# A backbone kernel on 8 cores: one chunk's shift and scale summed on TensorE, and a new order of the head

### Which function is being tuned?

```python
m = jnp.split((silu_c @ w_mod[i] + b_mod[i])[:, None, :], N_MOD, axis=-1)
h = h + 0.5 * m[2] * swiglu(modulate(rms_norm(h), m[0], m[1]), w_ff_in[i, 0], w_ff_out[i, 0])

def modulate(h, shift, scale):
    return h * (1 + scale) + shift
```

### Which lines change?

TensorE sums shift and scale for chunk 0 alone (1 MB), with the weights held and silu(c) as a moving column, so that the sums leave as columns; chunk 1 goes to VectorE's dots. All squares of x are made by ScalarE, after its copies of silu(c). Sets 2 and 3 are loaded ahead of the blocks of chunks 2 and 3, and TensorE takes chunks 0 and 1 for steps 0 and 1 before chunk 2. ScalarE and VectorE split sets 5 and 6 earlier, a flush of h goes ahead of the last up set's split, the norm's sum of two halves moves into the bias of the square root, and filler products are added around the layer norm.

The host's layout of the unit, the order of freed buffers and some semaphores follow and are left out.

```diff
@@ -135,11 +134,9 @@
     HEAD = 4
-    DIRECT = 2
+    DIRECT = 1
     HEAD_DOTS = 2 * (KD - DIRECT)
-    HEAD_ADDS = 1 + KD - DIRECT
-    ACT_SQUARES = [0, 2, 4, 6, 7]
+    HEAD_ADDS = KD
     RING = 8
@@ -260,7 +257,8 @@
                 w_hi[b], w_lo[b] = sa(f"w_hi{b}", [P, 16, P], F32R), sa(f"w_lo{b}", [P, 16, P], F32R)
-            with nc.sbuf_tensor("mod_first_in_w", [P, KD, MU], F32) as first_unit:
+            with nc.sbuf_tensor("mod_first_in_w", [P, KD, 2 * P], F32) as first_unit, \
+                    nc.sbuf_tensor("blocks_in_w", [P, 2, D], F32) as blocks_in_w:
                 pass
@@ -338,10 +336,10 @@
         silu_row = tmp_a[0:1].rearrange("p a n -> p (a n)")
-        first_row = tmp_b[0:1, 1]
         head_sq = normed_in_a
         diag = tmp_b[:, 0].rearrange("p (t n) -> p t n", t=TC)
-        head_blocks = [b[:, 2 * m:2 * m + 2] for b, pairs in ((ring_blocks, 4), (blocks_in_p, 2)) for m in range(pairs)]
+        head_blocks = [b[:, 2 * m:2 * m + 2] for b, pairs in ((blocks_in_w, 1), (ring_blocks, 4), (blocks_in_p, 2))
+                       for m in range(pairs)]
@@ -607,7 +603,8 @@
                 if pair < RING // 2:
-                    sp.wait_ge(s_mod_mac, 2 * (pair + 1))
+                    sp.wait_ge(s_mod_mac, 2 * (pair + 2))
                 else:
@@ -646,15 +643,14 @@
                 sp.dma_start(h[:, 2 * n:2 * n + 2], x_chunks[:, 2 * n:2 * n + 2]).then_inc(s_x_in[n], 16)
-            for half in range(2):
-                rows = slice(4 * half, 4 * half + 4)
-                sp.dma_start(first_unit[:, rows], w_mod_first[:, rows]).then_inc(s_unit_in[half], 16)
+            sp.dma_start(first_unit[:], w_mod_first).then_inc(s_unit_in, 16)
             for ch in range(2):
                 first_rows(0, ch)
+            head_load(1)
+            load_set(2)
+            load_set(3)
             head_load(2)
             head_load(3)
-            load_set(2)
-            load_set(3)
             for ch in range(2):
@@ -766,7 +762,7 @@
-                act.wait_ge(s_mod, max(k, 1))
+                act.wait_ge(s_mod, k + 1)
                 act.activation(a_hi[:, k], normed_in_a[:, k], ACT.Identity, bias=mod[:, 0, k:k + 1],
@@ -818,27 +814,25 @@
             act.activation(silu_c[:], vecs[:, C_COL:C_COL + KD], ACT.Silu).then_inc(s_silu_c, 1)
-            for k in ACT_SQUARES:
+            for n in range(2):
+                act.wait_ge(s_spread, n + 1)
+                act.activation(silu_b[:, n * MU:(n + 1) * MU], ps[SPREAD_BANKS[n]][:], ACT.Copy).then_inc(s_silu_b, 1)
+            for k in range(KD):
                 act.wait_ge(s_x_in[k // 2], 16)
-                act.activation(head_sq[:, k], h[:, k], ACT.Square).then_inc(s_row_sq[0], 1)
+                act.activation(head_sq[:, k], h[:, k], ACT.Square).then_inc(s_row_sq, 1)
             act.wait_ge(s_const, 4)
...
                            scale=1.0 / D).then_inc(s_std, 1)
-            for n in range(2):
-                act.wait_ge(s_spread, n + 1)
-                act.activation(silu_b[:, n * MU:(n + 1) * MU], ps[SPREAD_BANKS[n]][:], ACT.Copy).then_inc(s_silu_b, 1)
             first_hi(0, 0)
             first_hi(0, 1)
-            act.wait_ge(s_first_row, 1)
-            act.activation(first_row, ps[FIRST_UNIT_BANK][0:1, :], ACT.Copy).then_inc(s_row_copy, 1)
             modulated(0)
+            weights_hi(2)
             modulated(1)
+            weights_hi(3)
             modulated(2)
-            weights_hi(2)
             modulated(3)
-            weights_hi(3)
             first_hi(1, 0)
@@ -849,15 +843,14 @@
             silu(0, 1)
-            for i in range(2):
-                if i == 1:
-                    silu(1, 0)
-                product_hi(i, 0)
-                if i == 1:
-                    silu(1, 1)
-                product_hi(i, 1)
+            product_hi(0, 0)
+            product_hi(0, 1)
+            silu(1, 0)
             weights_hi(5)
+            silu(1, 1)
+            product_hi(1, 0)
             weights_hi(6)
+            product_hi(1, 1)
             for i in range(2, PAIRED + 2, 2):
@@ -1001,7 +994,8 @@
                 act.wait_ge(s_total, r + 1)
-                act.activation(win_std[0:WIN], win_sum[0:WIN], ACT.Sqrt, bias=eps_col[0:WIN],
+                act.wait_ge(s_sums, 2 * r + 2)
+                act.activation(win_std[0:WIN], square_sums[0:WIN, 1:2], ACT.Sqrt, bias=win_sum[0:WIN],
                                scale=1.0 / D).then_inc(s_win_std, 1)
@@ -1189,20 +1183,13 @@
-            squares = [0, 0]
-            for k in range(KD):
-                if k not in ACT_SQUARES:
-                    dve.wait_ge(s_x_in[k // 2], 16)
-                    dve.tensor_tensor(head_sq[:, k], h[:, k], h[:, k], ALU.mult).then_inc(s_row_sq[1], 1)
-                by_dve = int(k not in ACT_SQUARES)
-                squares[by_dve] += 1
-                dve.wait_ge(s_row_sq[by_dve], squares[by_dve])
+            for k in range(1, KD):
+                dve.wait_ge(s_row_sq, k + 1)
                 if k >= 2:
...
                     dve.wait_ge(s_sq_sum, k - 1)
-                if k >= 1:
-                    dve.tensor_tensor(sq_sum[:], sq_sum[:] if k >= 2 else head_sq[:, 0], head_sq[:, k],
-                                      ALU.add).then_inc(s_sq_sum, 1)
+                dve.tensor_tensor(sq_sum[:], sq_sum[:] if k >= 2 else head_sq[:, 0], head_sq[:, k],
+                                  ALU.add).then_inc(s_sq_sum, 1)
             dve.wait_ge(s_vec_in, 16)
@@ -1220,22 +1207,26 @@
             first_lo(0, 0)
-            first_lo(0, 1)
-            normed(range(2, 4))
-            dve.wait_ge(s_silu_b, 2)
             dve.wait_ge(s_vec, 2)
             first_unit_columns()
+            first_lo(0, 1)
+            dve.wait_ge(s_silu_b, 2)
+            head_dot(1, 0)
+            head_dot(1, 1)
+            head_columns(1)
+            head_lo(0)
+            normed(range(2, 4))
+            weights_lo(2)
+            head_lo(1)
             normed(range(4, KD))
+            weights_lo(3)
             for k in (2, 3):
...
                 head_columns(k)
-                head_lo(k - 2)
             head_lo(2)
-            weights_lo(2)
+            first_lo(1, 0)
             head_lo(3)
-            weights_lo(3)
-            first_lo(1, 0)
             first_lo(1, 1)
@@ -1277,17 +1268,16 @@
             product_lo(0, 1)
-            ring_dots(2)
             gate_product(1, 0)
+            weights_lo(5)
             product_lo(1, 0)
-            ring_dots(2)
             gate_product(1, 1)
+            weights_lo(6)
             product_lo(1, 1)
+            ring_dots(4)
             mod_columns(FIRST_RING, FIRST_RING + 2 * UC)
...
             dve.tensor_scalar(half_gate[:, 0], mod[:, 0, 2 * KD:3 * KD], 0.5, None, ALU.mult).then_inc(s_gate, 1)
-            weights_lo(5)
-            weights_lo(6)
             ring_dots(HEAD_FILL)
@@ -1324,8 +1314,8 @@
             product_lo(NI - 2, 1)
+            flush_round(round_of(NI - 3), TAIL_FILL[3])
             weights_lo(SET_NO["up", NI - 1, 1])
-            flush_round(round_of(NI - 3), TAIL_FILL[3])
             weights_and_dots(("down", NI - 2), TAIL_FILL[4])
@@ -1492,8 +1482,8 @@
                 unit_lo_to(ahead)
-                dve.wait_ge(s_sums, 2 * r + 2)
-                dve.tensor_tensor(win_sum[0:WIN], square_sums[0:WIN, 0:1], square_sums[0:WIN, 1:2],
+                dve.wait_ge(s_sums, 2 * r + 1)
+                dve.tensor_scalar(win_sum[0:WIN], square_sums[0:WIN, 0:1], 1.0 / D, EPS, ALU.mult,
                                   ALU.add).then_inc(s_total, 1)
@@ -1657,12 +1647,11 @@
                           skip_group_check=True).then_inc(s_spread, 1)
-            def first_unit_sums(ks):
-                for k in ks:
-                    if k % 4 == 0:
-                        pe.wait_ge(s_unit_in[k // 4], 16)
-                    ins = pe.matmul(ps[FIRST_UNIT_BANK][:], silu_c[:, k:k + 1].to_broadcast([P, P]), first_unit[:, k],
-                                    start=k == 0, stop=k == KD - 1, skip_group_check=True)
+            def first_unit_sums(v):
+                for k in range(KD):
+                    ins = pe.matmul(ps[FIRST_UNIT_BANK][:, v:v + 1], first_unit[:, k, v * P:(v + 1) * P],
+                                    silu_c[:, k:k + 1], start=k == 0, stop=k == KD - 1, skip_group_check=True)
                 return ins
@@ -1672,26 +1661,21 @@
             keep_warm(12)
-            pe.wait_ge(s_silu_c, 1)
-            first_unit_sums(range(2))
             pe.wait_ge(s_sq_sum, KD - 1)
...
             ins.then_inc(s_tok, 1)
-            first_unit_sums(range(2, 3))
+            pe.wait_ge(s_silu_c, 1)
+            pe.wait_ge(s_unit_in, 16)
+            first_unit_sums(0)
             for t in range(TC):
...
             ins.then_inc(s_rstd_b, 1)
-            first_unit_sums(range(3, KD)).then_inc(s_first_row, 1)
-            pe.wait_ge(s_row_copy, 1)
-            for j in range(2 * DIRECT):
```

(43 more changed lines are left out.)

### What does the profiler show before the change?

How to read it: one execution, slowest core, us unless ns; L and a number is a source line. 1 busy time by engine, 2 the same in 40 slices (tenths; PEclk the granted TensorE clock), 3 DMA queues, 4 the chain that set the end, 5 groups by cost and what they waited for, 6 DMA issues and landing times.

```text
span 803.9 us, 9287 instructions; the slowest of 8 cores (795.5 to 803.9 us)
## 1 busy us (share of the span) xinstructions
PE 776.1 (97%) x3682; PEld 604.9 (75%) x3682; DVE 681.5 (85%) x790; ACT 401.3 (50%) x437; POOL 18.5 (2%) x25
## 2 busy tenths in 40 slices
PE   7889899999999999999999999999999999799997
PEld 4678788888888888878897667676776668658784
DVE  3876879879878988988899888888988889989994
ACT  4633412212321231322568777777777763369883
POOL 0000000000000000000340000000000000100000
PEclk9999999999999999999999999999999999999999
DMA  8999999997998997999629899999999984279992
GB/s 247 287 306 337 342 322 313 341 338 251 332 341 281 326 340 252 329 330 299 217 61 290 290 315 338 339 344 328 343 343 344 346 279 173 103 223 334 343 348 75
DMA packets 33804, 234.94 MB, mean 292 GB/s; under 512 B 3681, under 2 KB 3809, under 8 KB 6498
## 3 DMA queue, kind: packets, MB, share of 16 engines
q1 hardware_dynamic: 33616, 234.11, 87.1%
q10 hardware_dynamic: 146, 0.25, 0.1%
HBM read 234.09 MB, written 0.26 MB: 291 GB/s over the span
## 4 chain that ended last, share of the span: by engine, by line
PE 79%; DVE 8%; DMA 7%; SPq 3%; ACT 2%; issue 1%; POOL 0%; ACTq 0%; DVEq 0%
PE bank L1644 13%; PE bank L1645 13%; PE bank L1646 13%; PE bank L1996 6%; PE bank L2000 6%; PE bank L1997 6%; DMA blocks_in_p<-mod_blocks 4%; PE bank L1650 3%; PE bank L1652 3%; PE bank L1651 3%; DMA raw_unit<-units 3%; PE bank L2033 2%; PE bank L2034 2%; DVE w_lo L1135 1%; SPq L623 1%; DVE set_lo L1168 1%
## 5 line engine op out<-in xcount | busy, mean ns | idle before, releaser
L1168 DVE TENSOR_TENSOR set_lo<-raw_unit,set_hi 128x2048 fp32r<-128x2048 f32 x87 | 195.2, 2284 | 0.1
L812 ACT ACTIVATE set_hi<-raw_unit 128x2048 fp32r<-128x2048 f32 x87 | 165.0, 1912 | 29.3 <-PE bank L1652 15.5
L1139 DVE SCALAR_TENSOR_TENSOR ring_blocks<-ring_blocks,silu_b 128x1024 f32<-128x1024 f32 x136 | 161.4, 1219 | 4.5 <-DMA ring_blocks<-mod_blocks 4.4
L1644 PE MATMUL bank<-a_hi,w_hi 128*128 128x512 f32 x336 | 131.4, 391 | 2.2 <-DVE a_lo L1189 2.2
L1646 PE MATMUL bank<-a_lo,w_hi 128*128 128x512 f32 x336 | 131.4, 391 | 0.0
L1645 PE MATMUL bank<-a_hi,w_lo 128*128 128x512 f32 x336 | 131.4, 391 | 0.0
L1996 PE MATMUL bank<-set_hi,x_split 128*96 128x512 f32 x208 | 82.5, 397 | 1.8 <-ACT x_split L1014 1.8
L785 ACT ACTIVATE tmp_a<-bank 128x512 f32<-128x512 f32 x22 | 13.1, 597 | 139.9 <-PE bank L1646 139.9
L1997 PE MATMUL bank<-set_lo,x_split 128*96 128x512 f32 x208 | 81.8, 393 | 0.0
L1135 DVE TENSOR_TENSOR w_lo<-raw_a,w_hi 128x2048 fp32r<-128x2048 f32 x31 | 70.8, 2287 | 6.5 <-ACT w_hi L764 6.3
L1644 PE MATMUL bank<-p_hi,w_hi 128*128 128x512 f32 (+1 forms) x192 | 72.2, 376 | 4.0 <-DVE w_lo L1135 2.6
(11 more groups left out here) (230 smaller groups left out, 1233.5 us busy)
## 6 DMA issues: line engine op xcount, KB each, us to landing
raw_unit<-units SPq DMA_DIRECT2D x90, 1024.0 KB, 13.1
ring_blocks<-mod_blocks SPq DMA_DIRECT2D x68, 1024.0 KB, 11.3
raw_a<-first_units SPq DMA_DIRECT2D x31, 1024.0 KB, 11.1
raw_unit_late<-units SPq DMA_DIRECT2D x10, 1024.0 KB, 14.1
gate_rows<-units SPq DMA_DIRECT2D x8, 1024.0 KB, 14.0
conv_memory<-units SPq DMA_DIRECT2D x7, 1024.0 KB, 14.5
h<-x_chunks SPq DMA_DIRECT2D x4, 512.0 KB, 8.3
mod_first_in_w<-mod_first SPq DMA_DIRECT2D x2, 1024.0 KB, 13.8
```

Of the source, the lines that this page charges most:

```text
L812: act.activation(set_of(v)[0][:], whole_of(v)[:], ACT.Copy).then_inc(s_unit_hi, 1)
L1139: dve.scalar_tensor_tensor(out=blk, in0=blk, scalar=1.0, in1=silu_b[:], op0=ALU.mult, op1=ALU.mult, accum_out=mod_dot[:, column:column + 1 ...
L1168: dve.tensor_tensor(lo[:], whole_of(v)[:], hi[:].bitcast(F32), ALU.subtract).then_inc(s_unit, 1)
L1644: pe.matmul(bank, wh, xh, start=start, stop=False, skip_group_check=True)
```

### How long did it take before?

| | before |
|---|---|
| time, median of 2 runs | 806.49 us (805.25 to 807.74) |
| profiled execution, its own time | 805.85 us |
| its span (slowest core, core 6) | 803.9 us (cores: 795.5 to 803.9 us) |
| busy TensorE / VectorE / ScalarE | 97% / 85% / 50% |
| chain that ended last | TensorE 79%, VectorE 8%, DMA 7%, SyncE's queue 3% |
| moved | 234.94 MB, mean 292 GB/s |

### What happened to the run time?

New time over old: 0.993, so faster.

| | before | after |
|---|---|---|
| time, median of all runs | 807.46 us (12 runs) | 801.00 us (13 runs) |
| ratio, 95% interval | | 0.993 (0.991 to 0.9949) |
| span of the profiled execution (cores) | 803.9 us (795.5 to 803.9) | 800.1 us (791.9 to 800.1) |
| busy TensorE / VectorE / ScalarE | 97% / 85% / 50% | 97% / 85% / 50% |

The kernel became 0.7% faster; 0.7% of 807.46 us is 5.65 us.

The account below looks back on a forecast made before the run. Chunk 6's transfers were taken to bound the head, TensorE the stretches of the other edits. Terms 0.5 + 3.5 + 1.4 + 0.7 + 0.5 = 6.6 us, cut to 5.5 for full transfers, gave 801.0 us, range 796.0 to 806.0.

Parts of the forecast that it names:

- the first wait with its clock: Sets 5 and 6 split ahead of four ring dots: TensorE's 2.6 us low-part wait and most of 1.5 us clock, 3.5 us.
- a wait for h: Flush of h ahead of the last up set's split: TensorE's wait for h goes, 1.4 us.
- The clock in that term: Clock given away around the low-part wait of sets 5 and 6: most of 0.04 x 38 = 1.5 us won back.
- 1.1 us off its sum for transfers: Gains may run into transfers that are full up to 110 us, so 5.5 us is taken instead of 6.6.
- The head: Chunk 6's blocks still land at about 54.6 us, so the earlier TensorE start and moved squares give 0 to 1 us.
- way to a slower kernel: Set 3's low part before chunk 2's dots: TensorE pauses cost 1.7 us each, three give 811 us; over 2% slower: 0.02.
- The moved sum of the norm: In four norms one small VectorE step of 0.17 us leaves the chain, an estimated 0.7 us.
- The fillers around the layer norm: Filler products around the layer norm win back at most 1.6 us of clock, counted as 0.5 us.

### Why the total came out as predicted, and the head did not

**The main cause.** The 0.7% come from what stands behind the head. With the head put back and all else kept, the kernel took 0.993 (0.9905 to 0.9955) of the time before, the same as the whole change, 0.993 (0.991 to 0.9949). The largest part is VectorE's low parts of weight sets 5 and 6, moved ahead of four dot products: TensorE had waited 2.6 us for them on all 8 cores, and that wait is gone on all 8. With them moved alone the kernel took 0.9963 (0.9945 to 0.9982), 3.0 us less, although the trace of that kernel shows most of the wait coming back later.

**The low parts and the flush: right in the waits, too high in the clock.** The prediction put 3.5 us on the first wait with its clock and 1.4 us on a wait for h, 4.9 us together. From the first silu to the last one of the first feed-forward block the cores took 306.5 us before and 302.1 after (medians of their own durations), 4.4 us less. The flush accounts for 1.7 us of it: the last part of that block went from 34.4 to 32.6 us on every core, with the flush alone as with the whole change, and alone it gave 0.9971 (0.9948 to 0.9993). That leaves 2.7 us for the first wait, little more than the wait of 2.6 us itself. The clock in that term, most of 1.5 us, was read on the slowest core: from 72 to 110 us three cores had a granted clock of 0.96 before, the other five 1.00, and all have 1.00 now. The prediction also took 1.1 us off its sum for transfers; such waits exist, since with the low parts moved alone VectorE waited 5.74 us for a ring block at 106 us, and TensorE 3.16 us at 158 us on that core.

**The head: this step failed.** The prediction said that the transfer of chunk 6's blocks sets the head in both orders, so that an earlier start is worth 0 to 1 us. It was read on the slowest core, and there it holds for the kernel before: VectorE's dots of chunks 4, 6 and 7 wait for DMA. But on cores 1, 3 and 4 of the kernel before TensorE had no wait in the head behind the one for the first chunk's low part, and their first silu came at 66.2 to 67.5 us. These are all of TensorE's waits on core 3 before, from 24 to 68 us; both end before 34 us:

```profile
PE bank L1721 <- DVE a_lo L1189: 1.6, 1, 1.6
PE bank L1691 <- ACT tmp_b L835: 0.7, 1, 0.7
```

With the change the first silu came at 68.6 us at the earliest. Chunk 6's blocks landed at 54.8 us on the slowest core, as the prediction had it, and yet no core waits for them. What sets the head now on seven of the eight cores, up to chunk 5's low part, is VectorE's own row of work; on core 3 that part ends TensorE's last wait at 56.0 us, and the first silu follows 12.6 us later. Chunk 1's two dots of 1.22 us joined it, and it also makes the low parts of sets 2 and 3 ahead of chunk 2's dots. From chunk 1's first dot to the first silu these seven cores take 43.5 to 43.6 us, although VectorE waits 1.1 to 1.4 us for chunk 7's blocks on three of them; with half of six dots left out, which frees 3.2 us of VectorE, the cores that transfers do not hold take 40.3 us. On the slowest core transfers do set the head, but those of chunk 5: VectorE waits 1.98 us for them, and the same stretch takes 46.8 us. TensorE starts its first products at 26.8 us in place of 29.4 on core 3, and then waits five times, four times for VectorE (0.19, 0.77, 1.20 and 1.39 us) and once for ScalarE (0.24 us). The prediction's way to a slower kernel was several such pauses at 1.7 us of clock each; the pauses came, but from 58 to 72 us the granted clock was 1.00 on all cores except the slowest (0.90).

**Why that cost did not show in the total.** In the two profiled executions the median core's first silu moved from 69.0 to 70.4 us, but the kernel is timed on its slowest core, and there it was 72.1 before and 72.0 after: the fast cores became slower, and the slowest stayed where it was. One execution each fixes the size poorly. Three others with the old head (the kernels with the low parts alone, the flush alone, and everything but the head) had a median of 69.3, 69.3 and 70.3 us and 76.5, 72.6 and 74.6 us on the slowest core. What repeats is the earliest core: 66.2 to 67.0 us in the four with the old head, 67.8 to 69.3 us in three with the new one. Some of the cost comes back behind the head. From the first silu to the last norm the kernel takes 638.95 us with the new head, and 639.9 us with the old one and all other edits (medians of the cores' own durations; 644.8 us before). With the old head TensorE waited for low parts 0.4 to 2.7 us on five cores; with the new one 0.4 to 1.5 us on three. Why the new head has fewer of them stays open. With the old head the three cores whose first silu came latest (72.8 to 74.6 us) had none, as if a later start spared them; but with the new head the three earliest cores (68.6 to 70.0 us) had none either.

**The small terms.** The moved sum of the norm was put at 0.7 us for four norms and is worth less: from one window norm to the next the median core takes 99.74 us before and 99.61 us after, 0.1 us for each. The fillers around the layer norm were put at 0.5 us and are worth 1.0 us as a median: the stretch behind them takes 13.6 us on every core with them, and 14.5 to 16.0 us when they alone are taken out of the changed kernel. What they win is the clock, and it varies: over 12 us around the start of that stretch it was 0.86 or 0.72 without them on most cores, and 1.00 on 8 of the 28 cores of four kernels without fillers, where the stretch took 13.7 us.

**The sum.** Predicted: 0.5 for the head, 4.9, 0.7, 0.5, less 1.1 for transfers, 5.5 us. Measured to the last norm, as differences of the medians of eight cores: -1.4 for the head, 5.2 for the feed-forward block with its later waits, 0.3 up to the layer norm and 1.0 behind it, 5.1 us; by the timed runs, 5.65 us. The total agrees because a head that gave nothing stood against a discount and a filler term that was too small, not because each step was right. That is in part luck, and so is the match of 801.0 us to the last digit: the prediction started from 806.49 us, the kernel before was then timed at 807.46.

### What carries over to other kernels?

Before costing a new order by its transfers, add up the work of the engine that consumes them, in its program order: here it was 43.5 us from the first added dot to the first silu on seven of eight cores, and one more chunk on VectorE's row used up an earlier start of TensorE. Read a stage on all cores, not on the slowest alone: blocks that held TensorE up by 2.2 us on the slowest core held up none of its work on three others, and a low clock there was a full clock on five. A wait that shows the same length on every core, as 2.6 and 1.4 us did, is the one to price.

### What was not expected of the hardware?

The sums of the first unit are now products with one moving column each. On core 3 TensorE is busy in full from 20 to 30 us (second column), and yet its granted clock (the third number from the end) falls to the lower level of 1.2 GHz while they run:

```profile
20.00:22.00 2.00, 2.00 (x15) 2.00 (x14) 1.30 (x3) 0.07 (x1) 0.00 (x0) 0.67 0.99 328
22.00:24.00 2.00, 2.00 (x10) 2.00 (x10) 1.28 (x3) 0.00 (x0) 0.00 (x0) 0.50 1.04 367
24.00:26.00 2.00, 2.00 (x6) 1.55 (x6) 2.00 (x3) 1.96 (x3) 0.00 (x0) 0.50 0.98 289
26.00:28.00 2.00, 2.00 (x7) 1.59 (x6) 1.97 (x6) 1.70 (x2) 0.00 (x0) 0.62 1.00 313
28.00:30.00 2.00, 2.00 (x10) 1.61 (x9) 2.00 (x4) 2.00 (x3) 0.00 (x0) 1.00 0.97 272
```

From 22 to 24 us all eight cores have 0.50. With 512-wide products in the same place, the kernel before had a clock of 1.00 on this core from 20 to 30 us, and on all eight from 22 to 24 us. The Trainium skill, "TensorE: Matmul & The Clock Gate", section "What's actually happening", says that the slower clock is the default and that activity of the engine releases it. Here TensorE's row is busy in full, and the clock is 0.50 all the same from 22 to 26 us: a full busy row in the profile did not mean the faster clock. What it cost was not measured by a run of its own. The second half of these sums took 3.24 us, where the first, at a clock of 1.00, had taken 1.93 us, and VectorE waited 0.7 us for it on this core, just ahead of the row of work that sets the head; the estimate from that is up to 0.7 us. TensorE's own slower products should have cost little, since it then waited 3.79 us in all for other engines before 57 us (0.19 + 0.77 + 0.24 + 1.20 + 1.39).
